# The delta pipeline of a two-block model: the scaling of the queries moved from GpSimd to VectorE

## The chip, the cores and the metric

One NeuronCore of a Trainium2 chip runs the whole program in one launch. The metric is device microseconds of one execution. Times are medians of several executions; a profiled execution is one more, with the hardware profiler on. TensorE is called PE here, its weight load PEld, VectorE DVE, ScalarE ACT, GpSimd POOL and SyncE SP, as in the profile.

## The reference, cut to what matters

The model is a first block of two layers (differential and windowed attention with an MLP) and a second block of two layers on 512 tokens of width 1024. Each layer of the second block has an mLSTM branch, a gated delta rule branch and a gated feed-forward part. The change lies in the gated delta rule: 8 heads of 128 by 128, in chunks (64 tokens in the reference; the kernel works with 4 chunks of 128 tokens, which computes the same).

```python
attn = jnp.einsum('nbhid,nbhjd->nbhij', qc, kc) * decay_mat
qe = qc * jnp.exp(gcum)[..., None]
...
def step(s_st, chunk):
    uc, wc, ac, qec, kdc, gec = chunk
    v_new = uc - jnp.einsum('bhld,bhdv->bhlv', wc, s_st)
    o = jnp.einsum('bhld,bhdv->bhlv', qec, s_st) + jnp.einsum('bhij,bhjv->bhiv', ac, v_new)
    s_new = s_st * gec[..., None, None] + jnp.einsum('bhld,bhlv->bhdv', kdc, v_new)
```

`qe` is the scaled query: the query times the exponential of the running decay. It is needed after `attn` (which takes the unscaled query) and before the scan over the chunks takes it.

## The kernel before, in words

The program is a row of stages, each a block of instruction streams for the five engines, and a stage ends when all its engines are done. Most stages are chains of dense matmuls (line 447). The function `delta_rule` (line 2485) is one stage of each layer of the second block, so it runs twice. It treats the 8 heads as 4 pairs (index `i`, 0 to 3), and the two heads of a pair (index `e`) side by side in separate halves of PSUM. All of it is written out by hand: the order of the instructions of each engine is the order of the loops in the code, and semaphores tie the engines together.

For each pair a triangular 128 by 128 matrix is inverted in levels (`b` = 1 to 6; `small` is 5, `levels` is 7). While pair `i` goes through its levels, the scan over the chunks of pair `i - 1` runs between them on PE (`scan`, lines 2697 to 2705), and the decay matrices of pair `i + 1` are prepared. The steps that the prediction follows:

- Levels 1 to 4 work on blocks of 32: PE multiplies (`in_blocks`, line 2600), ACT copies (line 2799), PE multiplies, DVE subtracts (line 2915) and transposes (line 2901).
- Level 5: DVE writes a part of the matrix from PSUM (`updated`, line 2918), ACT its sides (line 2812), and PE multiplies them (line 2645).
- Level 6: ACT copies (line 2797), PE multiplies (line 2664, which also waits for `u_cut` of POOL's `diagonal`), and DVE writes the last corner (line 2920, which raises `u_done`).
- Between levels 5 and 6 DVE does `first_level` of the next pair (line 2908 and a transpose, for each head): it subtracts two arrays in SBUF.
- Level 1 of the next pair on PE (line 2600) waits for that `first_level` and for `u_done`, and behind it in PE's order stand the 16 matmuls of `weights` (line 2593).
- POOL's loop: `mask_and_decay` of the next pair (line 2535), `by_level` of the next pair (lines 2559 and 2565), `diagonal` of this pair (line 2550, four small copies for each head), and `queries_scaled` of this pair (line 2541). `queries_scaled` waits for `u_cut` of the second head, for the product of queries and keys (`qk_done`), and for the exponentials (`eg_done`); it raises `qe_done`, which PE's `from_state` (line 2684) awaits in chunk 1 of the scan.
- DVE's loop by level: `attention` (line 2886) and `keys_scaled` (lines 2890 and 2891) at level 4, `updated` at each level, `first_level` at level 5, `values` (line 2895) at level 1 of the next pair.

The queries are an array of SBUF (`hb` in the profile), and so are the exponentials (`delta_eg`, written by ACT at line 2779). SP and the DMA queues have no part in this stage's steps.

Of the kernel before, what the change touches and what calls it, by code (L numbers as in the profile page):

```python
# [11 lines left out]
ALU = mybir.AluOpType  # L12
# [2472 lines left out]
def delta_rule(nc, ps, q, kv, rows, inverse, sel, pick, cols, mask4, level_masks, ident, acc, spare):  # L2485
# [3 lines left out]
    small, levels, pairs, HC, HB = 5, 7, GH // 2, CHUNK // 2, 32  # L2489
    LEVEL, PREPARE, SCAN, OUT = range(4)  # L2490
    quads = [slice(HB * n, HB * n + HB) for n in range(P // HB)]
    with stage(nc, "delta") as st:
# [17 lines left out]
        sems = [{x: st.sem(f"{x}{e}") for x in names} for e in range(2)]  # L2510
        picked, added = st.sem("picked"), st.sem("added")
        both = [(e, bufs[e], sems[e]) for e in range(2)]

        def bank(e, b):
            return ps[:, 4 * e + b, :].rearrange("p (c n) -> p c n", c=NCH)
# [5 lines left out]
        def wide(kind, h):  # L2521
            return cols[:, kind, :, h:h + 1].to_broadcast([P, NCH, CHUNK])

        def tile_of(kind, i, e):

            t = 2 * i + e
            return (kv[:, (kind - 1) * GH + t, :] if kind else q[:, t, :]).rearrange("p (c n) -> p c n", c=NCH)

        with nc.Block() as block:
            @block.gpsimd  # L2530
            def _(pool):
                def mask_and_decay(i, e, f, s):
                    if i:
                        pool.wait_ge(s["arg_done"], i)
                    nc.gpsimd.tensor_tensor(f["mg"][:, :, :], mask4, wide(NEG_G, 2 * i + e), ALU.add).then_inc(s["mg_done"], 1)

                def queries_scaled(i, e, f, s):
                    pool.wait_ge(sems[1]["u_cut"], i + 1)
                    pool.wait_ge(s["qk_done"], i + 1)
                    pool.wait_ge(s["eg_done"], i + 1)  # L2540
                    nc.gpsimd.tensor_tensor(tile_of(0, i, e), tile_of(0, i, e), f["eg"][i % 2][:, :, :], ALU.mult).then_inc(s["qe_done"], 1)

                def diagonal(i, e, f, s):
                    pool.wait_ge(s["zeros_set"], 1)
                    pool.wait_ge(sems[1]["nb_done"], min(i + 2, pairs))
                    pool.wait_ge(s["ut_done"], small * (i + 1))
                    if i:
                        pool.wait_ge(s["vn_filled"], NCH * i)
                    for n in quads:
                        ins = nc.gpsimd.tensor_copy(f["u"][n, :, n], f["ut"][i % 2][n, 0, :, :])  # L2550
                    ins.then_inc(s["u_cut"], 1)

                def by_level(i, e, f, s):

                    if i:
                        pool.wait_ge(s["n_done"], i + 1)
                        pool.wait_ge(*((sems[0]["nb_done"], i + 1) if e else (sems[1]["mg_done"], i + 1)))
                        for n in quads:
                            ins = nc.gpsimd.tensor_copy(f["nc"][n, :, :], f["big_n"][i % 2][n, :, n])
                        ins.then_inc(s["n_cut"], 1)  # L2560
                    pool.wait_ge(s["n_cut"], i + 1)
                    if i:
                        pool.wait_ge(s["y_filled"], (levels - 1) * (i - 1) + small - 1)
                        pool.wait_ge(s["first_done"], small * (i - 1) + 1)
                    nc.gpsimd.tensor_tensor(f["nb"][:, :, :, :],
                                            f["nc"][:, :, :].rearrange("p (a c) n -> p a c n", a=1).to_broadcast([P, small, NCH, HB]),
                                            level_masks[:, 0:small, :].rearrange("p b (a n) -> p b a n", a=1).to_broadcast([P, small, NCH, HB]),
                                            ALU.mult).then_inc(s["nb_done"], 1)

                for e, f, s in both:  # L2570
                    mask_and_decay(0, e, f, s)
                for e, f, s in both:
                    nc.gpsimd.memset(f["ty"][0:HB, :, HB:HC], 0.0)
                    nc.gpsimd.memset(f["u"], 0.0).then_inc(s["zeros_set"], 1)
                for e, f, s in both:
                    by_level(0, e, f, s)
                for i in range(pairs):
                    after = i < pairs - 1
                    for e, f, s in both if after else ():
                        mask_and_decay(i + 1, e, f, s)  # L2580
                    for e, f, s in both if after else ():
                        by_level(i + 1, e, f, s)
                    for e, f, s in both:
                        diagonal(i, e, f, s)
                    for e, f, s in both:
                        queries_scaled(i, e, f, s)

            @block.tensor
            def _(pe):
# [273 lines left out]
            def _(dve):  # L2863
# [4 lines left out]
                def keys_weighed(i, b, e, f, s):  # L2868
                    dve.wait_ge(s["spread"], 3 if i == 0 else 3 * i + 2)
                    dve.wait_ge(s["khat_done"], i + 1)  # L2870
                    nc.vector.tensor_tensor(f["kb"][:, :, :], tile_of(1, i, e), bank(e, b), ALU.mult).then_inc(s["kb_done"], 1)
# [11 lines left out]
                def attention(i, e, f, s):  # L2883
                    dve.wait_ge(s["qk_done"], i + 1)
                    dve.wait_ge(s["n_done"], i + 1)
                    nc.vector.tensor_tensor(f["att"][i % 3][:, :, :], bank(e, PREPARE), f["dm"][i % 3][:, :, :], ALU.mult).then_inc(s["att_done"], 1)

                def keys_scaled(i, e, f, s):
                    dve.wait_ge(s["turned_k"], i + 1)
                    nc.vector.tensor_tensor(f["kd"][i % 2][:, :, :], bank(e, PREPARE), wide(KD, 2 * i + e), ALU.mult).then_inc(s["kd_done"], 1)  # L2890
                    nc.vector.tensor_tensor(tile_of(1, i, e), bank(e, PREPARE), wide(BETA_E, 2 * i + e), ALU.mult).then_inc(s["kbe_done"], 1)

                def values(i, e, f, s):
                    dve.wait_ge(s["turned_v"], i + 1)
                    nc.vector.tensor_tensor(tile_of(2, i, e), bank(e, SCAN), wide(BETA, 2 * i + e), ALU.mult).then_inc(s["vb_done"], 1)
# [26 lines left out]
                def new_state(j, c):  # L2922
                    for e, f, s in both if j >= 0 else ():
                        dve.wait_ge(s["s_filled"], (NCH - 1) * j + c + 1)
                        if c == 0:
                            ins = nc.vector.tensor_copy(f["state"][:, :], bank(e, SCAN)[:, c, :])
                        else:
                            ins = nc.vector.scalar_tensor_tensor(f["state"][:, :], f["state"][:, :], cols[:, G_END, c, 2 * j + e:2 * j + e + 1],
                                                                 bank(e, SCAN)[:, c, :], ALU.mult, ALU.add)
                        ins.then_inc(s["s_done"], 1)  # L2930
# [13 lines left out]
                for i in range(pairs):  # L2944
                    after = i < pairs - 1
                    for b in range(1, levels):
                        if 2 <= b <= NCH:
                            new_state(i - 1, b - 2)
                        for e, f, s in both if b == 2 and after else ():
                            keys_weighed(i + 1, PREPARE, e, f, s)  # L2950
                        for e, f, s in both if b == small - 1 else ():
                            attention(i, e, f, s)
                        for e, f, s in both if i and b == 1 else ():
                            values(i - 1, e, f, s)
                        for e, f, s in both:
                            updated(i, b, e, f, s)
                        if i >= 2 and b == 1:
                            add_squares(i - 2)
                        for e, f, s in both if b == 1 and after else ():
                            khat(i + 1, PREPARE, e, f, s)  # L2960
                        for e, f, s in both if b == 2 and after else ():
                            arguments(i + 1, PREPARE, e, f, s)
                        for e, f, s in both if b == 3 and after else ():
                            lower(i + 1, PREPARE, e, f, s)
                        for e, f, s in both if b == small - 1 else ():
                            keys_scaled(i, e, f, s)
                        for e, f, s in both if b == small and after else ():
                            first_level(i + 1, e, f, s)
                for e, f, s in both:
# [228 lines left out]
```

## Time and profile before

| what | value |
|---|---|
| median of 3 executions | 3667.72 us (3664.33 to 3667.78) |
| the profiled execution, whole | 3668.01 us |
| its span from the first to the last instruction | 3666.2 us |
| granted PE clock, mean of the span | 0.976 of full speed |
| PE busy | 3530.8 us, 96% of the span |
| DVE busy | 1777.3 us, 48% |
| ACT busy | 1189.7 us, 32% |
| POOL busy | 164.2 us, 4% |

The profiled execution lies 1.8 us above its own span and 0.3 us above the median. A share of busy time is a mean over stages with different limits; the two delta stages lie near 1765 to 1917 us and 2936 to 3085 us of the span. In the rows below, a row of the timeline has the start, the time (of one instruction, or from the first to the last of as many as "x" says), engine, line, operation, output and inputs, and in brackets how long the engine was idle before it and what ended that.

### The profile page before, as it was taken

To read this page: it belongs to the slowest core of one execution; us is meant where nothing else is said; L and a number is where in the kernel's file an instruction comes from. 1 tells how busy PE (TensorE), PEld (TensorE's weight loads), DVE (VectorE), ACT (ScalarE), POOL (GpSimd) and SP (SyncE) were. 2 spreads that over 40 slices of the span, in tenths; PEclk is the share of its full clock that TensorE was granted. 3 is DMA by queue.
4 is the path that set the end of the run, shared out by engine and by line. 5 is a ranking of instruction groups with operands and counts; after the bars stand their busy time and mean duration, and the time that the engine had idled before them with its cause. 6 is when DMAs were issued, how large, how long until landed. Compare 5 with 4: busy or idle time off the path is not lost. (4 is left out here: it accounts for less than half of the span.)

```text
span 3666.2 us, 56694 instructions
## 1 busy us (share of the span) xinstructions
PE 3530.8 (96%) x23733; PEld 2947.5 (80%) x23733; DVE 1777.3 (48%) x2497; ACT 1189.7 (32%) x1794; POOL 164.2 (4%) x282
## 2 busy tenths in 40 slices
PE   8899999989999999999899999999999989999998
PEld 8758999986888877787778878887687777878887
DVE  5565524336534343437654643344434766463334
ACT  3353212226322244323343232224422334232222
POOL 0000000000000010000320010001000031010000
PEclk9999999999999999999889999999999989999999
DMA  3101222221322220222002222221022201222222
GB/s 130 59 2 70 86 94 86 81 72 31 119 93 95 89 81 35 90 83 81 25 10 102 81 104 86 103 86 70 26 103 90 81 3 42 93 81 96 105 84 94
DMA packets 49943, 278.74 MB, mean 76 GB/s; under 512 B 10237, under 2 KB 12925, under 8 KB 20538
## 3 DMA queue, kind: packets, MB, share of 16 engines
q1 hardware_dynamic: 48684, 274.29, 21.3%
q8 instruction: 168, 2.75, 0.3%
q10 hardware_dynamic: 1038, 1.26, 0.1%
q14 instruction: 53, 0.43, 0.0%
HBM read 273.28 MB, written 2.22 MB: 75 GB/s over the span
## 5 line engine op out<-in xcount | busy, mean ns | idle before, releaser
L447 PE MATMUL ps<-xs,ffn_w 128*128 128x512 f32 x2112 | 482.6, 390 | 5.3 <-ACT xs L302 2.8
L447 PEld LDWEIGHTS ps<-xs,ffn_w 128*128 128x128 f32 x2112 | 395.6, 188 | 91.6 <-issue 5.8
L447 PE MATMUL ps<-u,mlp_w 128*128 128x264 f32 (+1 forms) x2880 | 454.7, 320 | 0.0
L447 PEld LDWEIGHTS ps<-u,mlp_w 128*128 128x128 f32 x2880 | 415.9, 189 | 37.8
L447 PE MATMUL ps<-hn,mlp_w 128*128 128x264 f32 (+1 forms) x2304 | 363.7, 320 | 0.0
L447 PEld LDWEIGHTS ps<-hn,mlp_w 128*128 128x128 f32 x2304 | 332.4, 188 | 30.4 <-issue 0.5
L447 PE MATMUL ps<-xs,cv_w 128*128 128x512 f32 x1152 | 272.0, 396 | 2.5 <-DVE cv_w L695 2.5
L447 PEld LDWEIGHTS ps<-xs,cv_w 128*128 128x128 f32 x1152 | 215.3, 188 | 61.8 <-DVE cv_w L695 7.0
L447 PE MATMUL ps<-ff,ffn_w 128*128 128x512 f32 x1056 | 241.2, 390 | 0.0
L447 PEld LDWEIGHTS ps<-ff,ffn_w 128*128 128x128 f32 x1056 | 198.3, 188 | 41.9 <-issue 1.0
L563 ACT CAST ffn_w<-raw 128x2048 fp32r<-128x2048 f32 (+1 forms) x74 | 124.1, 1678 | 304.0 <-PE ps L447 264.0
L695 DVE TENSOR_TENSOR mlp_w<-raw,mlp_w 128x2048 fp32r<-128x2048 f32 x70 | 160.5, 2293 | 114.1 <-ACT mlp_w L563 114.1
L447 PE MATMUL ps<-hn,qk_w 128*128 128x264 f32 x1344 | 176.9, 294 | 10.2 <-DVE qk L810 10.2
L447 PEld LDWEIGHTS ps<-hn,qk_w 128*128 128x128 f32 x1344 | 173.1, 196 | 13.3 <-issue 12.7
L563 ACT CAST mlp_w<-raw 128x2048 fp32r<-128x2048 f32 x70 | 132.7, 1896 | 155.2 <-PE ps L447 125.3
L447 PE MATMUL ps<-xs,branch_a_w 128*128 128x512 f32 x768 | 181.9, 398 | 0.2 <-DVE branch_a_w L875 0.2
L447 PE MATMUL ps<-xs,branch_b_w 128*128 128x512 f32 x768 | 178.5, 393 | 1.1 <-DVE branch_b_w L695 1.1
L447 PE MATMUL ps<-hbs,branch_b_w 128*128 128x512 f32 x768 | 176.0, 390 | 0.0
L447 PEld LDWEIGHTS ps<-xs,branch_a_w 128*128 128x128 f32 x768 | 145.5, 190 | 35.7 <-issue 0.4
L447 PEld LDWEIGHTS ps<-xs,branch_b_w 128*128 128x128 f32 x768 | 145.0, 190 | 33.3 <-DVE branch_b_w L695 1.9
L447 PEld LDWEIGHTS ps<-hbs,branch_b_w 128*128 128x128 f32 x768 | 144.2, 188 | 30.8 <-issue 1.0
L859 DVE TENSOR_TENSOR ffn_res<-ffn_tmp,ps 128x512 f32<-128x512 f32 x44 | 30.3, 688 | 280.3 <-PE ps L447 278.1
(463 smaller groups left out, 4772.7 us busy)
## 6 DMA issues: line engine op xcount, KB each, us to landing
raw<-in_w_ffn_up SPq DMA_DIRECT2D x44, 1024.0 KB, 4.8
raw<-in_w_up SPq DMA_DIRECT2D x32, 1024.0 KB, 4.8
raw<-in_w_down SPq DMA_DIRECT2D x32, 1024.0 KB, 4.8
raw<-in_w_conv SPq DMA_DIRECT2D x24, 1024.0 KB, 4.8
raw<-in_w_ffn_down SPq DMA_DIRECT2D x32, 704.0 KB, 4.0
raw<-in_w_mqk SPq DMA_DIRECT2D x10, 1024.0 KB, 4.9
raw<-in_w_qk_even SPq DMA_DIRECT2D x9, 1024.0 KB, 4.8
raw<-in_w_mv SPq DMA_DIRECT2D x8, 1024.0 KB, 4.7
```

The source lines that it names most:

```text
L447: ins = nc.tensor.matmul(bank(u)[:, h, :], w[:, s, wp, k * g.bw + j * P:k * g.bw + (j + 1) * P], g.xs[:, xp, k, h * n:(h + 1) * n], start= ...
L563: nc.scalar.copy(w[:, s, 0, 0:g.kc * g.bw], ws.raw[:, s, 0:g.kc * g.bw]).then_inc(g.s["high_done"], 1)
L695: nc.vector.tensor_tensor(w[:, s, 1, 0:g.kc * g.bw], ws.raw[:, s, 0:g.kc * g.bw], w[:, s, 0, 0:g.kc * g.bw].bitcast(F32), ALU.subtract).th ...
L859: nc.vector.tensor_tensor(res[:, v, :, :], tmp[:, v, :, :], bank(slot_of(g, pos, 1)), ALU.mult).then_inc(freed, 2)
```

## The change

DVE scales the queries in place of POOL. The two instructions of a pair (one for each head) stand in DVE's order at level 5, behind `updated` of both heads (line 2918) and ahead of `first_level` of the next pair (line 2908). They keep the waits for `qk_done` and `eg_done`; the wait for `u_cut` goes. POOL's loop loses the step, and POOL's `mask_and_decay` has a wait for its own earlier `u_cut` more, from the third pair on.

```diff
                 def mask_and_decay(i, e, f, s):
                     if i:
                         pool.wait_ge(s["arg_done"], i)
+                    if i >= 2:
+                        pool.wait_ge(sems[1]["u_cut"], i - 1)
                     nc.gpsimd.tensor_tensor(f["mg"][:, :, :], mask4, wide(NEG_G, 2 * i + e), ALU.add).then_inc(s["mg_done"], 1)
-
-                def queries_scaled(i, e, f, s):
-                    pool.wait_ge(sems[1]["u_cut"], i + 1)
-                    pool.wait_ge(s["qk_done"], i + 1)
-                    pool.wait_ge(s["eg_done"], i + 1)
-                    nc.gpsimd.tensor_tensor(tile_of(0, i, e), tile_of(0, i, e), f["eg"][i % 2][:, :, :], ALU.mult).then_inc(s["qe_done"], 1)
...
                     for e, f, s in both:
                         diagonal(i, e, f, s)
-                    for e, f, s in both:
-                        queries_scaled(i, e, f, s)
...
+                def queries_scaled(i, e, f, s):
+                    dve.wait_ge(s["qk_done"], i + 1)
+                    dve.wait_ge(s["eg_done"], i + 1)
+                    nc.vector.tensor_tensor(tile_of(0, i, e), tile_of(0, i, e), f["eg"][i % 2][:, :, :], ALU.mult).then_inc(s["qe_done"], 1)
...
                         for e, f, s in both if b == small - 1 else ():
                             keys_scaled(i, e, f, s)
+                        for e, f, s in both if b == small else ():
+                            queries_scaled(i, e, f, s)
                         for e, f, s in both if b == small and after else ():
                             first_level(i + 1, e, f, s)
```

## Rows read from the trace of the kernel before

**Rows 1.** The page's first line.
```profile
span 3666.2 us, 56694 instructions
```
**Rows 2.** Busy time by engine in layer 1's delta stage: PE, PEld, DVE, ACT, POOL, then PE's granted clock.
```profile
1765.00:1917.00 152.00, 137.62 (x3096) 119.17 (x3096) 82.77 (x188) 55.79 (x162) 48.15 (x85) 0.85 0.01 3
```
**Rows 3.** One line's instructions (shortest, median, longest ns); PE's first use of scaled queries.
```profile
L2541 POOL TENSOR_TENSOR hb<-hb,delta_eg x16: 1261/1268/1377, 1803.9 to 3064.5; 128x512 f32<-128x512 f32 x16
...
1816.08 0.39 PE L2684 MATMUL ps<-hb,delta_state 128*128 128x128 f32 x2
```
**Rows 4.** Timeline of DVE, layer 1, end of pair 0.
```profile
1802.77 0.48 DVE L2918 TENSOR_SCALAR delta_ty<-ps 32x128 f32<-32x128 f32 x2
1803.29 0.34 DVE L2908 TENSOR_TENSOR delta_ut<-room,delta_nb 128x128 f32<-128x128 f32 x1
...
1803.90 0.25 DVE L2908 TENSOR_TENSOR delta_ut<-room,delta_nb 128x128 f32<-128x128 f32 x1
...
1805.00 0.42 DVE L2920 TENSOR_SCALAR room<-ps 64x256 f32<-64x256 f32 x1 [0.51 <-PE ps L2664]
```
**Rows 5.** Timeline of POOL, layer 1, end of pair 0.
```profile
1801.22 2.60 POOL L2550 COPY room<-delta_ut 32x128 f32<-32x128 f32 x8
1803.90 2.60 POOL L2541 TENSOR_TENSOR hb<-hb,delta_eg 128x512 f32<-128x512 f32 x2
```
**Rows 6.** Timeline of DVE, layer 1, end of pair 1.
```profile
1834.33 0.60 DVE L2918 TENSOR_SCALAR delta_ty<-ps 32x128 f32<-32x128 f32 x2 [0.61 <-PE ps L2659]
1834.96 1.33 DVE L2908 TENSOR_TENSOR delta_ut<-room,delta_nb 128x128 f32<-128x128 f32 x1
...
1836.57 0.78 DVE L2908 TENSOR_TENSOR delta_ut<-room,delta_nb 128x128 f32<-128x128 f32 x1
...
1837.72 0.75 DVE L2920 TENSOR_SCALAR room<-ps 64x256 f32<-64x256 f32 x2
```
**Rows 7.** Timeline of POOL, layer 1, end of pair 1.
```profile
1833.66 2.48 POOL L2541 TENSOR_TENSOR hb<-hb,delta_eg 128x512 f32<-128x512 f32 x2
1836.11 2.14 POOL L2535 TENSOR_TENSOR delta_mg<-room,gcols 128x512 f32<-128x512 f32 x2
```
**Rows 8.** Timeline of DVE, layer 1, end of pair 2 and of pair 3.
```profile
1868.49 0.60 DVE L2918 TENSOR_SCALAR delta_ty<-ps 32x128 f32<-32x128 f32 x2 [0.61 <-PE ps L2659]
...
1871.35 0.42 DVE L2920 TENSOR_SCALAR room<-ps 64x256 f32<-64x256 f32 x1
...
1899.48 0.42 DVE L2920 TENSOR_SCALAR room<-ps 64x256 f32<-64x256 f32 x1 [1.91 <-PE ps L2664]
```
**Rows 9.** Timeline of DVE, layer 2, end of pair 0.
```profile
2974.26 0.48 DVE L2918 TENSOR_SCALAR delta_ty<-ps 32x128 f32<-32x128 f32 x2
...
2976.50 0.42 DVE L2920 TENSOR_SCALAR room<-ps 64x256 f32<-64x256 f32 x1 [0.46 <-PE ps L2664]
```
**Rows 10.** Timeline of POOL, layer 2, end of pair 0.
```profile
2973.21 2.67 POOL L2550 COPY room<-delta_ut 32x128 f32<-32x128 f32 x8
```
**Rows 11.** Timeline of DVE behind the stage: two instructions with both inputs in SBUF.
```profile
1917.85 1.29 DVE L883 TENSOR_TENSOR xs<-h,xs 128x512 fp32r<-128x512 f32 x2
```
**Rows 12.** Timeline of PE behind pair 1, layer 1, then layer 2.
```profile
1838.24 1.08 PE L2600 MATMUL ps<-delta_ut,delta_nb 32*32 32x32 f32 x64 [0.47 <-issue]
1839.25 3.78 PE L2593 MATMUL ps<-room,kv 128*128 128x128 f32 x16
...
3009.42 0.79 PE L2600 MATMUL ps<-delta_ut,delta_nb 32*32 32x32 f32 x64 [0.85 <-issue]
3010.13 2.05 PE L2593 MATMUL ps<-room,kv 128*128 128x128 f32 x16
```
**Rows 13.** Busy time by engine in three stretches, columns as in rows 2.
```profile
1837.00:1843.00 6.00, 5.53 (x92) 5.08 (x93) 2.60 (x6) 2.87 (x7) 1.25 (x2) 0.50 0.01 3
...
2977.00:2980.00 3.00, 3.00 (x73) 2.83 (x73) 1.61 (x3) 0.53 (x2) 3.00 (x4) 0.50 0.03 5
3008.00:3014.00 6.00, 5.15 (x160) 4.30 (x160) 3.86 (x10) 4.14 (x10) 1.42 (x2) 1.00 0.01 3
```

## The prediction

> **What bounds the kernel now.** The order of reading was the page, the busy time of each engine in the delta stage, the list of one line's instructions, then the timelines of DVE, POOL and PE around the place of the change. The span is 3666.2 us [rows 1], and only two stages of it are touched. In layer 1's, PE is busy 137.6 of 152 us at a mean clock of 0.85 [rows 2]: PE paces the stage, with short waits. POOL is busy under a third of it. A stage ends in a barrier, so what is lost in it goes into the end one for one.
>
> The step that moves is off the path now. POOL's 16 instructions take 1268 ns each; the first two end at 1806.5 [rows 5], and PE first takes scaled queries at 1816.1 [rows 3]. Nobody waits for POOL here.
>
> The place that it moves to is on the path. I call the end of pair i in layer l turn (l, i). At turn (1, 1) DVE ends line 2918 at 1834.93, does two first levels with transposes, and starts line 2920 at 1837.72 with no idle time [rows 6]; its first half ends at 1838.14, and PE's next work, level 1 of the next pair, starts at 1838.24 after 0.47 us of idleness [rows 12]. So DVE sets when PE goes on, and the reader is to see this gap, from 2918 to 2920, as the thing to price.
>
> In that gap DVE is already held up. Line 2908 takes 0.25 us at its best [rows 4], and 1.33 and 0.78 at turn (1, 1) [rows 6]. The first began at 1834.96 while POOL's pair of line 2541 ran, to 1836.14 [rows 7], and ended at 1836.29; the second began at 1836.57 in the first mask instruction of line 2535, which by half of its 2.14 us ends at 1837.18, and ended at 1837.35. Both ended 0.15 to 0.17 us behind a POOL instruction. A DVE instruction with two inputs in SBUF thus waits until POOL's current one is over. The moved instruction has two inputs in SBUF too.
>
> **The change, part by part.** Removed: 2.5 us of POOL work for each pair, off the path, worth nothing by itself. POOL's next step, the masks, moves up into that place. The added wait for its own `u_cut` costs nothing, as POOL itself has done that copy earlier. No DMA and neither SP's nor POOL's DMA queue has a part in it. The waits that move to DVE (`qk_done`, `eg_done`) have been met: at level 4 `attention` has waited for the one, and the other came before the pair's level 1. PE's wait for the scaled queries is met some microseconds early either way.
>
> Added: two DVE instructions of 128x512 in each of eight turns, ahead of the two first levels and of line 2920 of both heads, for which PE waits. No row shows this very operation on DVE; two of its size and with both inputs in SBUF take 1.29 us [rows 11], about 0.6 each in a row. Without POOL the two first levels with transposes take 1.2 us (their starts lie 0.61 apart [rows 4]). What POOL adds is worked out by turn.
>
> - Turn (1, 0): DVE is free at 1803.29; POOL's eight copies, 0.33 each, run to 1803.82 [rows 5]. The first scaling gets in behind the copy that ends near 1803.5 and runs to 1804.1; a last copy, to 1804.4; the second scaling, to 1805.0; a mask instruction of 1.07 [rows 7], to 1806.1; first level and transpose, 0.15 and 0.31, to 1806.5, beside which the second mask starts and runs to 1807.3; the other first level and transpose, to 1807.7. Line 2920 stood at 1805.00 [rows 4]: 2.7 us late. That the two engines take turns is a choice; where DVE keeps its place, 1803.29 + 1.29 + 1.2 makes 1805.8, 0.8 late. I take 2.7, as rows 6 and 7 show a waiting DVE let in between two POOL instructions, and expect the same the other way round.
> - Turn (1, 1): POOL's masks, now right behind the copies, fill 1833.66 to 1835.8. The scalings run from there to 1837.1 and the first levels, now free of POOL, to 1838.3, against 1837.72: 0.6 late. With DVE first, 1834.96 + 2.5 makes 1837.45, 0.3 early.
> - Turn (1, 2): there are no masks for a fifth pair, so POOL is idle: 1869.09 + 2.5 makes 1871.6, against 1871.35 [rows 8]: 0.25 late by either reckoning.
> - Turns (1, 3) and (2, 3) have no first level, and DVE idles 1.91 us ahead of line 2920 [rows 8]. 1.29 us fit: nothing. If PE's line 2664 came over 0.6 us sooner, they would begin to show.
> - Turn (2, 0): POOL's copies run from 2973.21 to 2975.88 [rows 10], past DVE's 2974.74 [rows 9]. With copies and scalings in turn, line 2920 comes near 2977.7 instead of 2976.50: 1.2 late. With DVE first, 0.8; with a mask ahead of the second first level, 2.3.
> - Turns (2, 1) and (2, 2) have gaps as in layer 1, within 0.1 us: 0.6 and 0.25.
>
> The sum is 2.7 + 0.6 + 0.25 + 1.2 + 0.6 + 0.25 = **5.6 us**. Its ends are 0.8 - 0.3 + 0.25, twice, or 1.5 us, and 5.6 + 1.1, or 6.7. PE has its 16 weight matmuls of line 2593 right behind, so a late start is not made up. The profiled execution took 3668.0, which is 0.3 above the median: 3668.0 + 5.6 - 0.3 = 3673.3.
>
> One thing is left out of the sum: PE's clock. After turn (1, 1) the granted clock is 0.50 for six microseconds (1.2 of 2.4 GHz), and line 2593 takes 3.78 us; after turn (2, 1) it stays at 1.00, and takes 2.05 [rows 12, 13]. The fall does not follow the length of the wait: PE idled 0.85 us right ahead of the stretch that kept its clock, and it was busy all through 2977 to 2980, behind turn (2, 0), at 0.50 [rows 12, 13]. So I count no change, with three microseconds for each fall of six as what one gained or lost is worth. The Trainium skill ("TensorE: Matmul & The Clock Gate", HAM oscillation) says that a wait between bursts of matmuls puts PE back to its lower clock, burst after burst; by that rule the longer waits would cost the clock at the one turn that kept it, and the sum would be 8.6. The trace agrees only in part, as the two turns just named show.
>
> **The rivals.** *POOL does not hold the scaling up.* Then the lower end holds: 1.5 us, 3669.2. For it speaks that DVE's first levels were let in at once between POOL's copies at turn (1, 0), 0.34 us; against it rows 6.
>
> *The clock falls more.* This is the one that ends on the other side. Longer waits of PE at (1, 0), (2, 0) and (2, 1) let it fall at (2, 1), 3 us, and stretch a fall of three microseconds to six, 1.5: 5.6 + 4.5, less 0.3, gives 3677.8. It decides as soon as the clock costs 1.7 us more, that is with one long fall. For it: four of six turns wait longer by half a microsecond or more. Against it: rows 13.
>
> *The clock falls less*, since the turns come at other moments: two long falls gone are worth 6 us, 3667.3. All six turns at full clock would be needed for over 7 us of gain, and nothing in the rows makes that likely.
>
> That the change does not do what it says can hardly be: the same product is formed, from the same arrays.
>
> **How the numbers follow.** About 0.2%, 7.3 us, is what a measurement of this kernel can tell from no change. The forecast has 0.47, the scaling that is not held up 0.14, the clock that falls more 0.30, the clock that falls less 0.09, of which a third is beyond 7.3 us with the lower end of the sum. So faster 0.03, same 0.47 + 0.14 + 0.06 - 0.01 = 0.66, and slower 0.31, where the 0.01 is the forecast's own upper edge. The range reaches from just below the case of less falling, 3666.5, past that of more falling, to 3680: below lie some 0.05, above some 0.1.
>
> **What would show it.** In the profile after: line 2541's work on DVE at 0.7 us where POOL is idle (pair 2) and over 1 us at pair 1; POOL's line 2535 right behind line 2550; the gap from 2918 to 2920 at pair 1 near 3.4 us where it was 2.8, at pair 0 of layer 1 near 4.5 where it was 1.75, unchanged at pair 3; line 2908 back to 0.25 at pairs 1 and 2. The delta stages together should be some 5.6 us longer, and nothing else. I am wrong if the gaps grow as said and PE starts no later, if DVE's scalings take 0.7 us everywhere, or if line 2593 has moved between 2.05 and 3.78 at more turns than one.

## The result, and the profile after

The changed kernel takes 3675.65 us (median of 10 executions, 3672.22 to 3678.01), the kernel before in the same comparison 3667.75 (10 executions, 3663.83 to 3673.30). The ratio is 1.0020, interval 1.0012 to 1.0029: 7.9 us slower, 0.21%, at the edge of what was called distinguishable. Among the experiments below it was timed again: 1.0020, 1.0011 to 1.0029.

The page's first lines answer to [rows 1]. The profiled execution took 3675.84 us.

```profile
span 3674.0 us, 56702 instructions
...
PE 3535.4 (96%) x23733; PEld 2950.7 (80%) x23733; DVE 1783.1 (49%) x2513; ACT 1190.1 (32%) x1794; POOL 146.1 (4%) x266
```

POOL lost its 16 instructions (282 before, 266 now), and DVE gained them. The lines of the code have moved: DVE's line 2917 is what 2918 was, 2907 was 2908, 2919 was 2920, and 2885 is the scaling. The timeline of DVE at the ends of pairs 0, 1 and 3 of layer 1, to be held against [rows 4, 6, 8]:

```profile
1800.06 0.48 DVE L2917 TENSOR_SCALAR delta_ty<-ps 32x128 f32<-32x128 f32 x2
1800.58 1.39 DVE L2885 TENSOR_TENSOR hb<-hb,delta_eg 128x512 f32<-128x512 f32 x2
1801.89 0.37 DVE L2907 TENSOR_TENSOR delta_ut<-room,delta_nb 128x128 f32<-128x128 f32 x1
...
1803.16 0.89 DVE L2919 TENSOR_SCALAR room<-ps 64x256 f32<-64x256 f32 x2
...
1833.13 0.60 DVE L2917 TENSOR_SCALAR delta_ty<-ps 32x128 f32<-32x128 f32 x2 [0.61 <-PE ps L2653]
1833.76 1.99 DVE L2885 TENSOR_TENSOR hb<-hb,delta_eg 128x512 f32<-128x512 f32 x2
1835.67 0.28 DVE L2907 TENSOR_TENSOR delta_ut<-room,delta_nb 128x128 f32<-128x128 f32 x1
...
1836.85 0.75 DVE L2919 TENSOR_SCALAR room<-ps 64x256 f32<-64x256 f32 x2
...
1899.06 0.42 DVE L2919 TENSOR_SCALAR room<-ps 64x256 f32<-64x256 f32 x1 [0.59 <-PE ps L2658]
```

And POOL beside them, against [rows 5, 7]; line 2546 is the copy of the diagonal, 2537 the mask:

```profile
1798.97 3.48 POOL L2546 COPY room<-delta_ut 32x128 f32<-32x128 f32 x8
1802.60 2.08 POOL L2537 TENSOR_TENSOR delta_mg<-room,gcols 128x512 f32<-128x512 f32 x2
...
1829.80 2.62 POOL L2546 COPY room<-delta_ut 32x128 f32<-32x128 f32 x8
1832.56 2.04 POOL L2537 TENSOR_TENSOR delta_mg<-room,gcols 128x512 f32<-128x512 f32 x2
```

At pair 1 the scalings wait, as foretold: two take 1.99 us instead of the 1.29 that they take at turn (1, 2), where POOL is idle, and POOL's masks run to 1834.60. At pair 0 it is the other way round: two scalings take 1.39, so DVE waited only 0.1, and POOL's eight copies are drawn out from 2.60 to 3.48. PE's level 6 product (line 2658, which was 2664) takes what POOL copies, and now PE waits for POOL there at the first turn of either layer, which it did not do before:

```profile
1802.60 0.99 PE L2658 MATMUL ps<-room,delta_ty 64*64 64x64 f32 x8 [0.34 <-POOL room L2546]
...
2977.17 1.08 PE L2658 MATMUL ps<-room,delta_ty 64*64 64x64 f32 x8 [0.45 <-POOL room L2546]
```

So at the first turns of this profile PE is held up by POOL's copies, and hardly by DVE's last corner (0.08 us and nothing).

At pair 3 line 2919 still waits for PE, after 0.59 us of idleness where it was 1.91: the cover held, and the gap is the same.

The gap from the end of line 2917 to the start of 2919, in us (before in brackets): turn (1, 0) 2.62 (1.75), (1, 1) 3.12 (2.79), (1, 2) 2.42 (2.26), (2, 0) 2.72 (1.76), (2, 1) 3.11 (2.78), (2, 2) 2.43 (2.26). These are 2.8 us more in all. From PE's first product of the stage to the start of its last group of products, the two stages took 147.0 and 143.5 before, and take 148.0 and 149.7: 7.2 us more. What PE waits at the six turns, ahead of level 6's product and of level 1, grew from 1.8 to 4.1 us in all. So the gaps are not the whole of it. What else changed is PE's clock. Its timeline behind turn (1, 1), and then (2, 1), against [rows 12]:

```profile
1837.37 1.08 PE L2594 MATMUL ps<-delta_ut,delta_nb 32*32 32x32 f32 x64 [1.18 <-DVE room L2919]
1838.38 3.78 PE L2587 MATMUL ps<-room,kv 128*128 128x128 f32 x16
...
3011.89 1.07 PE L2594 MATMUL ps<-delta_ut,delta_nb 32*32 32x32 f32 x64 [1.18 <-DVE room L2919]
3012.89 3.78 PE L2587 MATMUL ps<-room,kv 128*128 128x128 f32 x16
```

PE now waits 1.18 us, for DVE, at both, and both have the slow weights. Ten microseconds behind each of the six turns, first before the change (columns as in [rows 2]; the clock is the third number from the end):

```profile
1804.00:1814.00 10.00, 9.88 (x248) 8.78 (x247) 5.35 (x14) 3.35 (x10) 4.50 (x4) 0.83 0.01 3
1836.00:1846.00 10.00, 9.53 (x177) 7.79 (x174) 5.07 (x13) 4.72 (x12) 2.25 (x3) 0.66 0.01 2
1870.00:1880.00 10.00, 10.00 (x239) 8.44 (x237) 4.82 (x13) 4.82 (x13) 0.31 (x1) 0.66 0.02 3
2975.00:2985.00 10.00, 10.00 (x255) 8.84 (x253) 5.76 (x16) 3.60 (x11) 5.29 (x7) 0.83 0.02 4
3007.00:3017.00 10.00, 9.15 (x253) 7.30 (x252) 7.22 (x17) 5.44 (x14) 2.42 (x3) 1.00 0.01 3
3039.00:3049.00 10.00, 9.67 (x246) 8.20 (x244) 5.22 (x14) 5.17 (x14) 0.27 (x1) 0.83 0.01 3
```

and after it:

```profile
1802.00:1812.00 10.00, 9.58 (x233) 8.44 (x232) 5.29 (x14) 2.86 (x9) 2.49 (x4) 0.66 0.01 3
1836.00:1846.00 10.00, 8.82 (x202) 7.04 (x201) 4.72 (x13) 3.76 (x10) 0.00 (x0) 0.66 0.01 2
1870.00:1880.00 10.00, 9.51 (x233) 8.01 (x232) 4.65 (x13) 4.82 (x13) 0.00 (x0) 0.66 0.02 3
2976.00:2986.00 10.00, 9.55 (x236) 8.40 (x234) 5.37 (x15) 2.77 (x9) 3.03 (x4) 0.66 0.01 2
3010.00:3020.00 10.00, 8.82 (x168) 7.00 (x165) 4.84 (x14) 4.28 (x10) 0.00 (x0) 0.66 0.01 2
3044.00:3054.00 10.00, 9.63 (x237) 8.10 (x235) 4.78 (x14) 4.71 (x13) 0.00 (x0) 0.66 0.01 2
```

A mean of 0.66 is a stretch of 6.8 us at 1.2 GHz, half of the full 2.4, called long below (the mean is a third short of full, so about two thirds of the 10 us are at half); 0.83 is half as much, called short; 1.00 is none. Before, two of six turns are long; after, all six.

### The profile page after: what moved, and what is told of

The parts are those of the page before. It is cut to its first block and busy times, and to the rows that moved or that the text cites. A ratio compares the mean times of both kernels' runs of the same rounds, so it can differ in the third digit from the quotient of the medians.

```text
span 3674.0 us, 56702 instructions
## 1 busy us (share of the span) xinstructions
PE 3535.4 (96%) x23733; PEld 2950.7 (80%) x23733; DVE 1783.1 (49%) x2513; ACT 1190.1 (32%) x1794; POOL 146.1 (4%) x266
```

## The experiments

Theory A: the scalings stand where PE waits for DVE, so the gaps grow, and the longer waits make the long stretches at half clock the rule. Theory B: it costs that DVE does the work at all, or that its scalings and POOL's work hold each other up. Theory C: PE limits the turns, and its clock is chance. Theory D came later: the first turn decides those that follow. Twelve runs were made; each is an edit of the changed kernel unless said otherwise. The kernel before ran beside them, with medians of 3666.43, 3667.03 and 3666.12 us in the three groups; ratios are to it. A profile shows one execution, and some lie far from their run's median, so what one profile shows of the clock is weak evidence by itself.

**The scalings behind the last corner** (twice).

```diff
-                        for e, f, s in both if b == small else ():
+                        for e, f, s in both if b == small + 1 else ():
                             queries_scaled(i, e, f, s)
```

> The two scalings of a pair stay on VectorE but stand behind the last corner of level 6 instead of ahead of the next pair's first level; nothing else differs from the changed kernel. Theory A (the loss is the place: VectorE's gap ahead of the last corner grew by 2.8 us over six turns, and the longer waits of TensorE brought longer stretches at half clock): the gap falls to 1.8 to 2.3 us at every turn, shorter than before the change too, since GpSimd's scalings are gone from it, at least two of the six long stretches at half clock shorten, and the time is 2 to 6 us under the kernel before (3662 to 3666). Theory B (the loss is that VectorE does the work at all: its queue is later everywhere, or the port that it shares with GpSimd is taken at another place): still 4 to 8 us over the kernel before. Theory C (the turns are limited by TensorE and the stretches of clock are chance): within 2 us of the kernel before, with any number of long stretches.

> The kernel with all scalings behind the last corner once more, for a second profile and more times. Theory A: gaps 1.75 to 1.91 as before, stretches at half clock of 6.8 us at no more than two of the six turns, 0 to 4 us under the kernel before. Theory C (the clock is chance): any number of long stretches, and the same time as the kernel before within 2 us.

Measured 3665.34, ratio 0.9996 (0.9985 to 1.0006), and 3666.88, 1.0004 (0.9994 to 1.0014). The gaps are 1.75 to 1.92 at all turns. So DVE can do this work at no cost that shows, in a place for which PE does not wait: theory B's first half falls. But a shorter gap than before the change bought nothing, against A's number; both times are within C's 2 us. The second profile had three long stretches, more than A gave: with short gaps the clock is left to chance, and the times spread (3661.73 to 3674.02). The execution of that profile took 3673.71 us, well over the median, and its two stages have 87.7 us at half clock, near the 90.4 of the changed kernel, against 75.1 in the first profile (3667.95).

**The place taken twice.**

```diff
                         for e, f, s in both if b == small else ():
                             queries_scaled(i, e, f, s)
+                        for e, f, s in both if b == small else ():
+                            nc.vector.tensor_tensor(f["kb"][:, :, :], f["eg"][i % 2][:, :, :], f["eg"][i % 2][:, :, :], ALU.mult)
```

> The changed kernel with the two scalings' place taken twice: two more VectorE products of the same size with both inputs in SBUF, whose output goes to a buffer that is dead at that time. Theory A: the gap ahead of the last corner grows by 1.3 us more at six turns (not at the two last pairs beyond 0.6), 7.6 to 9 us in all, and as the stretches at half clock are already at full length, the time grows by that and little more: 7 to 11 us over the changed kernel, 15 to 19 over the kernel before. Theory C (TensorE limits the turns): 0 to 3 us over the changed kernel.

Measured 3688.52, ratio 1.0063 (1.0043 to 1.0083): some 14 us over the changed kernel, from four executions. The gaps grew by 1.2 at the second and third turns and 0.6 at the last ones as expected, but by 2.9 and 2.6 at the first, where POOL's masks held up the added products (in layer 1, 2.97 us for the two) or the first levels (in layer 2): 11.5 us in all. The two stages of its profile are 11.0 us longer than those of the changed kernel, with 4 us more at half clock. So gaps of this size go into the time nearly in full, and theory C falls. The time is above A's range, in part because the gap grew by more than I had reckoned; its profile is of its fastest execution (3683.35), so the rest of the median stays open.

**Both kernels again.**

> The kernel before the change once more, for a second profile of it. Theory A (the longer gap makes the long stretches at half clock the rule): in the kernel before they are a matter of chance, so this execution too has two to four of the six turns with a long one, though not at the same turns as the first. Theory C (the clock is chance in both kernels): the count is anything from none to six.

> The changed kernel once more, for a second profile and for times beside the other experiments. Theory A: again five or six long stretches at half clock behind the six turns, VectorE's gaps as in the first profile to 0.1 us, and 6 to 10 us over the kernel before. Theory C: the gaps the same, but two to four long stretches, and a time that spreads as that of the kernel before does.

The second profile of the kernel before (3668.44 us) has clocks of 0.83, 1.00 and 0.83 behind the turns of layer 1, and 0.83, 0.66 and 0.66 in layer 2: two long ones again, in the other layer. The second of the changed kernel (median 3674.04) has 0.66 six times again. Gaps are as in the first but for turn (1, 0), 3.41 instead of 2.62, where a mask got in ahead of a first level. In two profiles of each kernel this bears out A: what is chance before the change is the rule after it.

The four stages of the kernel before also give the clock's price. With 43.3, 32.5, 30.7 and 44.4 us at half clock they took 147.0, 143.5, 142.2 and 148.4 us. That is 4.8 us for 12.6 in layer 1 and 4.9 for 11.9 in layer 2, about 0.4 us each. The two profiles of the kernel with late scalings give more in layer 1, 6.0 us for 12.6, or near 0.5.

**A copy in that place that does not meet POOL**, and the scalings late.

```diff
+                        for e, f, s in both if b == small + 1 else ():
+                            queries_scaled(i, e, f, s)
                         for e, f, s in both if b == small else ():
-                            queries_scaled(i, e, f, s)
+                            nc.vector.tensor_copy(f["kb"][:, :, :], bank(e, PREPARE))
```

> The scalings behind the last corner, as in the first experiment, and in the place that they had in the changed kernel a copy of 128x512 for each head that reads PSUM and so does not meet GpSimd at the shared port; its output goes to a buffer that is dead there. Gap near 2.4 us at the six turns (2.1 in the middle ones if GpSimd's masks still hold the first level up), against 1.75 to 1.91 in the first experiment. Theory A: the gap alone brings the loss, so four or more long stretches at half clock and 5 to 9 us over the first experiment. Theory B (the scalings' meeting with GpSimd is what costs): 0 to 3 us over the first experiment. Theory C: 3 to 4 us over it, the gap's own 0.5 to 0.6 us at six turns and nothing of the clock.

Measured 3673.35, ratio 1.0015 (1.0006 to 1.0024): by the ratios 7 us over the first run with late scalings and 4 us over the second, whose interval meets this one. The copies took 1.29 us for two at every turn, so POOL did not hold them up. This speaks for a gap that brings a loss without the scalings meeting POOL; but the profile shows another mixture than A said. The gaps at the first turns were 3.6 and 3.2, since the masks met the first levels, and long stretches came there alone; the other four had 2.3 us, and a short stretch or none. The profile is of the slowest of eleven executions (3676.34), and its two stages are only 4.3 us longer than before the change, so the rest of its time lies elsewhere.

**The masks out of the way.** POOL does them in its idle time, ahead of its cuts of the next pair.

```diff
-                    if i >= 2:
-                        pool.wait_ge(sems[1]["u_cut"], i - 1)
+                    if i >= 3:
+                        pool.wait_ge(sems[1]["u_cut"], i - 2)
...
-                        pool.wait_ge(*((sems[0]["nb_done"], i + 1) if e else (sems[1]["mg_done"], i + 1)))
+                        pool.wait_ge(*((sems[0]["nb_done"], i + 1) if e else (sems[1]["mg_done"], min(i + 2, pairs))))
...
-                    for e, f, s in both if after else ():
-                        mask_and_decay(i + 1, e, f, s)
+                    for e, f, s in both if not i else ():
+                        mask_and_decay(1, e, f, s)
+                    for e, f, s in both if i + 2 < pairs else ():
+                        mask_and_decay(i + 2, e, f, s)
                     for e, f, s in both if after else ():
                         by_level(i + 1, e, f, s)
```

> The changed kernel with GpSimd's masks moved ahead of its cuts of the next pair, into its idle time, so that no masks run beside the scalings. Gaps: 2.4 to 2.5 at the second and third turns where the changed kernel has 3.1 and 2.4, and 2.5 at the first. Theory A in its strict form (the length of the gap): the second turn now as the third, still six long stretches, and 0.7 us less at two turns, 1 to 3 us under the changed kernel. Theory B (the meeting with GpSimd is the loss): 4 to 8 us under the changed kernel, the level of the kernel before.

Measured 3668.89, ratio 1.0006 (0.9996 to 1.0015), 5 us under the changed kernel. DVE's timeline at the end of pair 1, layer 1, and the clocks behind the six turns:

```profile
1834.98 1.29 DVE L2887 TENSOR_TENSOR hb<-hb,delta_eg 128x512 f32<-128x512 f32 x2
1836.19 0.28 DVE L2909 TENSOR_TENSOR delta_ut<-room,delta_nb 128x128 f32<-128x128 f32 x1
...
1837.37 0.75 DVE L2921 TENSOR_SCALAR room<-ps 64x256 f32<-64x256 f32 x2
```

```profile
1804.00:1814.00 10.00, 9.21 (x243) 8.19 (x242) 6.20 (x17) 3.11 (x9) 0.00 (x0) 0.83 0.01 3
1836.00:1846.00 10.00, 9.51 (x252) 7.56 (x251) 6.71 (x18) 5.07 (x14) 0.00 (x0) 1.00 0.01 3
1867.00:1877.00 10.00, 9.51 (x318) 7.95 (x316) 6.38 (x18) 5.40 (x15) 0.00 (x0) 1.00 0.01 3
2969.00:2979.00 10.00, 9.58 (x233) 8.44 (x232) 5.30 (x14) 2.81 (x9) 0.36 (x2) 0.66 0.01 2
3002.00:3012.00 10.00, 9.51 (x242) 7.78 (x242) 5.82 (x16) 5.07 (x13) 0.00 (x0) 0.83 0.01 2
3035.00:3045.00 10.00, 9.51 (x313) 8.00 (x312) 6.31 (x20) 5.08 (x14) 0.00 (x0) 1.00 0.01 3
```

The scalings are back to 1.29, and the second turns' gaps to 2.42 from 3.1; the others are as they were, to 0.1 us. With 0.7 us less at two turns, five of six long stretches are gone in this profile, and 5 of the 8 us in the median. The execution of this profile took 3665.63 us, well under the median of 3668.89, so others may have more. So with the first pair in place, much of the loss went with the scalings' meeting with the masks, as B's second half said, and, as far as this profile goes, by way of the clock, as A said. The strict form of A, by which a gap of 2.4 is enough for a long stretch, falls.

**Only the first pair, and all but the first.**

```diff
-                        for e, f, s in both if b == small else ():
+                        for e, f, s in both if b == (small + 1 if i else small) else ():
                             queries_scaled(i, e, f, s)
```

The converse has `(small if i else small + 1)`.

> The scalings stand where the change put them for the first pair of a layer alone, and behind the last corner for the other three pairs. Gaps: 2.6 at the two first turns, 1.9 at the others. Theory A (each turn's longer wait makes its own long stretch at half clock): long stretches of 6.8 us at the two first turns, at most two among the other four, and a time of 2 to 4 us over the kernel with all scalings late (near 3668). Theory D (the first turn sets the moment of all that follow): the long stretches go on at the later turns of the layer, five or six in all, and 5 to 8 us over it.

> The converse: behind the last corner for the first pair, and where the change put them for the others. Gaps: 1.75 at the two first turns, 3.1 and 2.4 at the second and third. Theory A: short stretches or none at the first turns, long ones of 6.8 us at all four others, and 3 to 6 us over the kernel with all scalings late (near 3670). Theory D: as in the kernel before the change, two or three long stretches among the four, and 1 to 3 us over it, by the gaps alone.

Measured 3669.38, ratio 1.0008 (0.9999 to 1.0016), and 3669.43, 1.0007 (0.9997 to 1.0016). Each has some 3 us of the loss, though both intervals reach 1. With the first pair only, the first turns are long in both layers, then short, then none: a long first turn did not make the later ones long, and D falls in its plain form. With all but the first, only two of six turns are long, (1, 2) and (2, 0), and the second turns are short in spite of gaps of 3.1. A's "all four" fails. In the changed kernel a gap of 3.1 had a long stretch in both layers of both profiles, each time behind a first turn that was long too; here it had a short one in both layers, in layer 2 although the first turn was long. Here, too, the scalings of the second turns met the masks, and 5 of the 8 us were gone all the same, so that meeting is not enough by itself. With the masks out of the way, the first pair alone and the others alone, some 2 to 3 us of loss are left each time, with intervals that overlap: how the 8 us divide is not shown.

**Filler on PE**, 128x128 matmuls whose output is overwritten: one for each head ahead of level 6's product and four behind it, in the changed kernel and in the kernel before; and three behind it alone, with the scalings late.

```diff
+                        for e, f, s in both if b == levels - 1 else ():
+                            pe.wait_ge(s["kbe_done"], i + 1)
+                            keep_busy(nc, ps[:, 4 * e + PREPARE, :], ident, 1)
                         for e, f, s in both:
                             apply(i, b, e, f, s)
+                        if b == levels - 1 and i < pairs - 1:
+                            keep_busy(nc, ps[:, PREPARE, :], ident, 4)
```

> The changed kernel with TensorE given filler matmuls of 128x128 at each turn, whose output is overwritten: one for each head ahead of the level 6 product and four behind it. Theory A: TensorE's waits at the turn are filled, the stretches at half clock behind the turns shorten or go (from six of 6.5 us to under three), and the kernel is 4 to 10 us faster than the changed kernel without filler, near 3666 to 3671. Theory B: the filler only delays what stands behind it, 0 to 5 us slower than the changed kernel. To be read against the same filler in the kernel before: by A the two differ by the gap alone, 2 to 4 us, by B by the whole 8.

> The kernel before the change with the same filler matmuls at each turn. Theory A: its five stretches at half clock, 23 us in all, shorten or go, and it is 2 to 8 us faster than the kernel before (3660 to 3666), and 2 to 4 us faster than the changed kernel with filler. Theory B: as fast as the kernel before or slower by the filler, up to 5 us, and 8 us faster than the changed kernel with filler.

> The scalings behind the last corner, and three filler matmuls of TensorE behind the level 6 product of a turn, none ahead of it. Theory A: TensorE's activity at the turn is kept up without delaying VectorE's gap (1.75 to 1.95 us), the long stretches at half clock go at most turns, the filler itself costs 0.5 us at six turns, and the time is 2 to 8 us under the kernel before. Theory C: 0 to 4 us over the first experiment, by the filler.

Measured 3667.10, ratio 1.0005 (0.9994 to 1.0016), for the changed kernel with filler; 3672.71, 1.0019 (1.0008 to 1.0030), for the kernel before with it; 3666.82, 0.9999 (0.9989 to 1.0008), with filler behind alone. Ten microseconds behind each of the six turns of the changed kernel with filler:

```profile
1802.00:1812.00 10.00, 10.00 (x208) 8.95 (x209) 4.69 (x13) 2.21 (x6) 2.09 (x2) 0.66 0.01 2
1836.00:1846.00 10.00, 10.00 (x257) 8.13 (x256) 6.85 (x18) 5.17 (x13) 0.00 (x0) 1.00 0.01 3
1868.00:1878.00 10.00, 10.00 (x263) 8.40 (x260) 5.79 (x16) 5.54 (x14) 0.00 (x0) 1.00 0.01 3
2973.00:2983.00 10.00, 10.00 (x244) 8.69 (x242) 6.33 (x16) 2.74 (x8) 1.10 (x2) 0.83 0.01 3
3005.00:3015.00 10.00, 9.98 (x256) 8.00 (x255) 6.64 (x17) 5.07 (x13) 0.00 (x0) 1.00 0.01 3
3037.00:3047.00 10.00, 10.00 (x262) 8.39 (x261) 5.83 (x16) 5.54 (x14) 0.00 (x0) 1.00 0.01 3
```

In the changed kernel the filler took the stretches at half clock down from six long ones to one and a short one, and most of the loss with it (5.5 of 7.3 us by the ratios), although the gaps were as large or larger. That is the clearest sign that the clock is the larger part. In the kernel before, the gaps rose to 2.4 to 2.8, and it lost; its profile is of its fastest execution (3669.01), with one long and one short stretch behind the six turns and a further long one behind the last pair. The profiles show what the filler trades: the two stages took 297.7 us with 90.4 at half clock in the changed kernel and 292.0 with 58.0 with filler; in the kernel before, 290.5 with 75.8 and 294.2 with 64.8. At 0.4 us for each one at half clock, an estimate from the four stages above, the filler itself costs 7 to 8 us in either kernel; the changed kernel had more half clock to win back. That the medians of the two kernels with filler lie 5.6 us apart is not explained by these profiles, whose stages differ by 2.2. The late version with filler had two short stretches and no gain: the filler costs what the clock gives. None of these kernels is faster than the kernel before by more than its interval.

## Why the prediction was right, and where it was not

- **What bounds the kernel** held in the main. DVE's gap is what PE waits for at the second and third turns, and the place decides (taken twice, it cost 14 us more; the same work late cost nothing that shows). The move off POOL was worth nothing by itself. What the prediction put at nothing without a word is PE's wait for POOL: its level 6 product stands behind the copies that the scalings draw out, and it waited 0.34 and 0.45 us for them at the first turns.
- **The sum** of 5.6 us for the gaps was too large: 2.8 in the first profile, and 3.5 in the second. The step that failed is that the two engines take turns at the first turns, 2.7 and 1.2 late: DVE all but kept its place between POOL's short copies, and POOL was held up (3.48 for 2.60). They came 0.87 and 0.96 late, near the 0.8 of the case that it named and did not take; the second profile, with 1.66 at turn (1, 0), shows that the mask can get in. The second turns were put at 0.6 and came at 0.33, the third at 0.25 and came at 0.16.
- **PE's clock** was counted at no change, and there the forecast went wrong; its rival, the clock that falls more, is what happened, with (2, 1) losing its clock and the three short stretches becoming long. Of the 7.2 us of the two stages, some 5.8 go to the clock and 1.4 to the gaps: they had 14.6 us more at half clock (90.4 against 75.8), at 0.4 us each. That is worked out, not shown by a run with the clock held; at 0.5 us each, nearly all of it would be the clock's. The prediction's own sign for this miss came as well: line 2593 went from 2.05 to 3.78 at turn (2, 1), and from 3.37 and 3.00 to 3.78 at (1, 0) and (2, 0). The Trainium skill ("TensorE: Matmul & The Clock Gate", "A second HAM failure mode: psum-queue depth-cycling") says that very short idle times of PE between groups of matmuls, where they are frequent enough, make its clock go back and forth. The trace of the changed kernel agrees, with 1.18 us of waiting at turn (2, 1) and a clock of 0.66 behind it; the run with all but the first pair agrees in part, with nearly the same wait there, 1.16, and only a short stretch. The section that the prediction names (of the Trainium skill, the same page, "HAM oscillation") is about waits for DMA several times as long as these, so it bears less on this kernel than the prediction made of it.
- **The rivals.** That POOL does not hold the scaling up was half true (at pair 0, not at pair 1). The falling of the clock was priced at 4.5 us on top of the gaps, and came near 5.8 by the estimate above.
- **The numbers.** 3673.3 was forecast and 3675.65 measured, inside the range; 7.9 us lies just past the 7.3 that parts "same" from "slower". That the forecast came within 2.4 us is luck in good part: a sum for the gaps that was some 4 us too high stood in for a clock that was put at nothing.

## What to carry to other kernels

Before work moves to an engine, look for whom that engine holds up at the new place: the same two instructions cost 8 us ahead of a step that TensorE awaits and nothing that shows a few instructions later. Look also at what the engine that is relieved does next, because its following step moves up and may meet the moved one. Where TensorE waits in a regular rhythm, a few tenths of a microsecond can turn a clock that falls now and then into one that falls each time, so that the price is a multiple of the wait.

## What was not expected of the hardware

DVE and POOL held each other up in both directions, and which one waited changed with what POOL was doing: the same two scalings took 1.29 us on DVE where POOL was idle, 1.39 to 1.50 beside POOL's copies, where it was POOL that lost (its eight copies took up to 3.48 us instead of 2.60), and 1.99 beside POOL's masks. And the stretches at half clock are not set by a wait's length alone: a gap of 3.1 us at the second turn had a long stretch in both layers of both profiles of the changed kernel, and a short one in both layers when the first pair's scaling stood late; a gap of 2.3 to 2.4 had anything from none to long. What else decides it was not settled. One candidate is the moment at which a turn comes, as every edit moves the turns in time along with the waits: the last corners of the first two pairs of layer 1 start 32.7 us apart before the change, 33.7 after it and 31.6 or 31.9 with the scalings late. No run here varied the moment alone.
